# Four more raw weight places, another order of the second feed-forward block, bank-by-bank norm sums, and 26 identity matmuls

## The diff under test

Four more raw places lie over key and value tiles that the compression has finished with, and are filled as soon as it has. The second feed-forward block's stream order has gu two steps ahead of down (before: one). At the output projection and the last down step, the last two units are done bank by bank, so that bank 4 is complete before bank 5; ScalarE's squares and VectorE's products follow per bank. The input of the second feed-forward block is formed as sig * scale + u_tok from products prepared during attention, and h_tok is updated afterwards. Identity matmuls (14, 4 and 8, of 128x128) are put in front of three turns. The diff, cut (tile placement and counters left out):

```diff
-RAWS, MORE = 3, 8
+RAWS, MORE = 3, 12
-FFN2_STEPS = [("gu", 0)] + [x for t in range(ITERS) for x in ([("gu", t + 1)] if t < LAST else []) + [("down", t)]]
+FFN2_STEPS = [("gu", 0), ("gu", 1)] + [x for t in range(ITERS) for x in ([("gu", t + 2)] if t + 2 < ITERS else []) + [("down", t)]]
...
+    w_more = [place(f"w_more{i}", [P, 4, UNIT], F32, at0) for i, at0 in enumerate([f_at, x_at, more_at])]
...
+            sp.wait_ge(w1_used, 2 * NW1)
+            for u in range(RAW_MORE + RAWS, RAW_MORE + RAWS + 4):
+                sp_load(sp, u)
...
                 if v == len(BOTH):
+                    pe_.wait_ge(rb_kept, 3)
+                    for _ in range(14):
+                        pe_.matmul(PS[:, norm_bank(4), 0:P], ident[:, :], ident[:, :], start=True, stop=True)
                     tiles_together(range(v, v + LATER_TOGETHER))
...
-    FFN2_EVENTS.update({FFN2_AT["gu", t + 1] + (1 if t > 0 else -1) + SLOTS: ("split", t) for t in range(LAST)})
+    FFN2_EVENTS.update({FFN2_AT["gu", t + 1] + (1 if t > 2 else 2) + SLOTS: ("split", t) for t in range(LAST)})
...
-            def bank_squares(r, done, scaled):
-                tok_square(r, PS[:, 4, :], 0, HALF, 0, done)
-                tok_square(r, PS[:, 5, :], HALF, HALF, 1, (tok_scaled, scaled))
+            def bank_squares(r, nth, done):
+                tok_square(r, PS[:, 4, :], 0, HALF, 0, (first_bank_done, nth))
+                tok_square(r, PS[:, 5, :], HALF, HALF, 1, done)
...
+                if it == 2:
+                    dve.wait_ge(gains_loaded, 16)
...
+                    dve.tensor_tensor(u_tok[:, :], h_tok[:, :], early_gains[:, 2, :], ALU.mult).then_inc(gains_joined, 1)
+                    dve.wait_ge(gains_joined, 1)
+                    dve.tensor_tensor(early_gains[:, 2, :], early_gains[:, 1, :], early_gains[:, 2, :], ALU.mult).then_inc(gains_joined, 1)
...
-            gained(early_gains[:, 1, :], 1)
+            gained(sig, early_gains[:, 2, :], 0, 1)
             join_squares(MIX_NORM, 2)
+            gained(sig, early_gains[:, 2, :], 1, 2)
+            scale = tok_reciprocal(MIX_NORM)
...
+                dve.scalar_tensor_tensor(u_tok[:, cols], sig[:, cols], scale, u_tok[:, cols], ALU.mult, ALU.add).then_inc(u_tok_ready, 1)
+            for b in range(2):
+                gained(t_tok, early_gains[:, 1, :], b, 2)
             lo_set(2)
             lo_set(3)
+            residual(scale, 4)
...
+            def bank_by_bank(units, x):
+                for u in units:
+                    pe_.wait_ge(lo_ready, rounded(u))
+                for bank in (4, 5):
+                    for i, u in enumerate(units):
+                        mm = moving(u, x[i], (bank,), ((bank - 4) * HALF,), False, i == len(units) - 1)
+                        if bank == 5:
+                            mm.then_inc(unit_used, 1)
+                    if bank == 4:
+                        mm.then_inc(first_bank_done, 1)
...
+            for _ in range(4):
+                pe_.matmul(PS[:, 0, 0:P], ident[:, :], ident[:, :], start=True, stop=True)
             turn_set(2, u_tok, (u_tok_ready, 1))
...
-                        if t >= 1 and j == 1:
+                        if t >= 1 and j == (2 if t <= 3 else 1):
                             turn_h2(t - 1)
...
+                    if t == LAST - 1:
+                        turn_h2(LAST)
+                    if t == LAST:
+                        bank_by_bank([u0, u0 + 1], [[x[:, t % 2, c * P:(c + 1) * P] for x in (h2_hi, h2_lo)] for c in range(2)])
+                        continue
...
+            for _ in range(8):
+                pe_.matmul(PS[:, 1, 0:P], ident[:, :], ident[:, :], start=True, stop=True)
             turn_set(4, h_tok, (tok_h, 3))
```

More of the change, by code:

```diff
@@ L326, in build @@
     kwT = over_h.take("kwT", [P, WINW])
+    gk_at = over_h.at
     gk = over_h.take("gk", [P, PAIRS, SEQ])
@@ L364, in build @@
     kend = over_u.take("kend", [P, NT, PAIRS * P])
-    assert over_u.at == more_at + 4 * MORE // 2 * UNIT
-    w_more = [place("w_more0", [P, MORE // 2, UNIT], F32, x_at), place("w_more1", [P, MORE // 2, UNIT], F32, more_at)]
+    assert over_u.at == more_at + 4 * 4 * UNIT
+    w_more = [place(f"w_more{i}", [P, 4, UNIT], F32, at0) for i, at0 in enumerate([f_at, x_at, more_at])]
+    assert MORE == 4 * len(w_more)
     early_gains = over_u.take("early_gains", [P, len(EARLY_GAINS), D])
+    over_q = Region(over_u.at, u_end)
     qz = over_u.take("qz", [P, HEADS, 2, P])
@@ L376, in build @@
     sig = over_prob.take("sig", [P, D])
[L379 to L383, removed]
+    t_hi = over_q.take("t_hi", [P, KC, P], F32R)
+    t_lo = over_q.take("t_lo", [P, KC, P], F32R)
+    over_gk = Region(gk_at, gk_at + 4 * PAIRS * SEQ)
+    t_tok = over_gk.take("t_tok", [P, D])
+    u_tok = over_gk.take("u_tok", [P, D])
     over_g = Region(g_at, x_at + 4 * KC * SEQ)
@@ L425, in build @@
     mask_rounded = sem("mask_rounded")
-    gains_loaded, late_loaded, p_loaded = sem("gains_loaded"), sem("late_loaded"), sem("p_loaded")
+    gains_loaded, gains_joined, late_loaded, p_loaded = sem("gains_loaded"), sem("gains_joined"), sem("late_loaded"), sem("p_loaded")
     p_hi_ready, p_lo_ready = sem("p_hi_ready"), sem("p_lo_ready")
@@ L436, in build @@
     turned, t_hi_ready, t_lo_ready = sem("turned"), sem("t_hi_ready"), sem("t_lo_ready")
-    unit_used, e_kept = sem("unit_used"), sem("e_kept")
+    unit_used, first_bank_done, e_kept = sem("unit_used"), sem("first_bank_done"), sem("e_kept")
     tok_squared, tok_joined, tok_rms, tok_rstd, tok_scaled, tok_h, u_tok_ready = (
@@ L455, in raw @@
         i = raw_slot(u)
-        return w_raw[:, i, :] if i < RAWS else w_more[(i - RAWS) // (MORE // 2)][:, (i - RAWS) % (MORE // 2), :]
+        return w_raw[:, i, :] if i < RAWS else w_more[(i - RAWS) // 4][:, (i - RAWS) % 4, :]
     def loads_to(u):
@@ L1779, in _ @@
             sp.wait_ge(go_done, 1)
-            for u in range(RAW_MORE + RAWS, RAW_MORE + RAWS + MORE // 2):
+            for u in range(RAW_MORE + RAWS + 4, RAW_MORE + RAWS + 8):
                 sp_load(sp, u)
             sp.wait_ge(pv_done, len(KEY_TILES))
-            for u in range(RAW_MORE + RAWS + MORE // 2, RAW_MORE + RAWS + MORE):
+            for u in range(RAW_MORE + RAWS + 8, RAW_MORE + RAWS + MORE):
                 sp_load(sp, u)
@@ L1887, in _ @@
             round_to(U_OUT + SLOTS + 2, U_OUT + KC + SLOTS - 2)
-            bank_squares(MIX_NORM, used(U_OUT + KC), 1)
+            bank_squares(MIX_NORM, 1, used(U_OUT + KC))
             tok_sqrt(MIX_NORM, (tok_joined, 1))
@@ L1923, in _ @@
             act.activation(tok_stat[:, 1, PLE_NORM + 1:PLE_NORM + 2], eps[:, 0:1], ACT.Sqrt)
-            bank_squares(FFN2_NORM, used(U_GATE), 3)
+            bank_squares(FFN2_NORM, 2, used(U_GATE))
             tok_sqrt(FFN2_NORM, (tok_joined, 2), doubled=True)
@@ L1964, in join_squares, with gained, residual @@
                    .then_inc(tok_joined, 1)
-            def gained(gain, squared):
-                dve.tensor_tensor(t_tok[:, HALF:D], PS[:, 5, :], gain[:, HALF:D], ALU.mult).then_inc(tok_scaled, 1)
+            def gained(to, gain, b, squared):
+                cols = slice(b * HALF, (b + 1) * HALF)
                 dve.wait_ge(tok_squared, squared)
-                dve.tensor_tensor(t_tok[:, 0:HALF], PS[:, 4, :], gain[:, 0:HALF], ALU.mult).then_inc(tok_scaled, 1)
-            def residual(r, nth, after_half=None):
-                scale = tok_reciprocal(r)
+                dve.tensor_tensor(to[:, cols], PS[:, 4 + b, :], gain[:, cols], ALU.mult).then_inc(tok_scaled, 1)
+            def residual(scale, nth):
                 dve.wait_ge(tok_scaled, nth)
@@ L1979, in residual @@
                     dve.scalar_tensor_tensor(h_tok[:, cols], t_tok[:, cols], scale, h_tok[:, cols], ALU.mult, ALU.add).then_inc(tok_h, 1)
-                    if after_half is not None:
-                        after_half(b)
             def sum_branches(x):
@@ L2053, in _ @@
                                       gla_causal[:, :].unsqueeze(1).to_broadcast([P, HEADS, P]), ALU.mult).then_inc(a_masked, 1)
+                if it == 2:
+                    dve.wait_ge(gains_loaded, 16)
+                    dve.wait_ge(qz_ready, 5)
+                    dve.wait_ge(v_act, owner_rank(V_AT["h", 0]))
+                    dve.wait_ge(v_dve, owner_rank(V_AT["h", 1]))
+                    dve.tensor_tensor(u_tok[:, :], h_tok[:, :], early_gains[:, 2, :], ALU.mult).then_inc(gains_joined, 1)
+                    dve.wait_ge(gains_joined, 1)
+                    dve.tensor_tensor(early_gains[:, 2, :], early_gains[:, 1, :], early_gains[:, 2, :], ALU.mult).then_inc(gains_joined, 1)
                 if 4 <= it < 8:
@@ L2084, in _ @@
                 dve_rest(dve, u)
-            dve.wait_ge(*used(U_OUT + KC))
-            gained(early_gains[:, 1, :], 1)
+            dve.wait_ge(gains_joined, 2)
+            gained(sig, early_gains[:, 2, :], 0, 1)
             join_squares(MIX_NORM, 2)
-            def ffn2_input(b):
```

(34 more changed lines are left out.)

## The computation

```python
# x: [1, 1024, 1024] fp32, d_ff = 2816; g_*: RMS-norm gains
h = x + 0.5 * rmsnorm(swiglu(rmsnorm(x, ffn1_pre_g)), ffn1_post_g)
proj = rmsnorm(h, mix_pre_g) @ w_in               # q, k, v and gates of two mixers
mix = concat([nsa(proj), gla(proj)]) @ w_out      # block-sparse attention, gated linear attention
h = h + rmsnorm(mix, mix_post_g)
f = (silu(u @ wg) * (u @ wu)) @ wd                # u = rmsnorm(h, ffn2_pre_g)
h = h + 0.5 * rmsnorm(f, ffn2_post_g)
e = p @ ple_proj
h = h + rmsnorm(e * sigmoid(h @ ple_gate), ple_post_g)
```

## The kernel as it stood

| what | value |
|---|---|
| median of 3 runs | 1079.91 us |
| profiled execution: time / span of its slowest core | 1077.09 us / 1075.3 us |
| PE busy, share of the span | 1038.5 us, 97% |
| DVE busy | 731.7 us, 68% |
| ACT busy | 427.9 us, 40% |
| mean granted TensorE clock, slowest core | 0.988 |
| HBM read | 106.76 MB |
| slowest core, 880 to 900 us: DMA share / DVE busy | 0.11 / 7.35 us |
| slowest core, 960 to 980 us: DMA share / DVE busy | 0.98 / 19.94 us |

### Profiler output for the unedited kernel

One profiled execution on the slowest core, in us unless ns is written; L12 is line 12 of the kernel. 1 busy time (PEld: TensorE's weight loads), 2 busy tenths in 40 slices (PEclk: granted clock), 3 DMA queues, 4 the chain that ended last, 5 costly groups with the idle time before them and its releaser, 6 DMA issues. The chain is left out here.

```text
span 1075.3 us, 12997 instructions; the slowest of 8 cores (1066.6 to 1075.3 us)
## 1 busy us (share of the span) xinstructions
PE 1038.5 (97%) x4908; PEld 851.5 (79%) x4908; DVE 731.7 (68%) x1106; ACT 427.9 (40%) x684; POOL 3.6 (0%) x18
## 2 busy tenths in 40 slices
PE   7999999999999999999999999989999999989985
PEld 6878888888888888888888888867897866868765
DVE  5896856667575867667585757887613535789875
ACT  6663223232323223232323134542313446487774
POOL 0000000000000000000000000000000000000000
PEclk9999999999999999999999999998999999999997
DMA  8112111121111111121211115101542142799990
GB/s 256 40 40 79 59 40 59 40 79 40 55 44 59 59 42 57 50 69 40 73 34 51 59 59 183 72 0 66 178 155 98 40 123 79 237 298 328 330 331 21
DMA packets 32573, 108.12 MB, mean 101 GB/s; under 512 B 3688, under 2 KB 4480, under 8 KB 32256
## 3 DMA queue, kind: packets, MB, share of 16 engines
q1 hardware_dynamic: 32368, 107.25, 31.1%
q10 hardware_dynamic: 144, 0.05, 0.0%
HBM read 106.76 MB, written 0.52 MB: 100 GB/s over the span
## 5 line engine op out<-in xcount | busy, mean ns | idle before, releaser
L841 PE MATMUL PS<-x_op,r_hi 128*128 128x512 f32 x1120 | 344.8, 389 | 0.0
L841 PEld LDWEIGHTS PS<-x_op,r_hi 128*128 128x128 f32 x1120 | 210.2, 188 | 43.7
L841 PE MATMUL PS<-x_op,r_lo 128*128 128x512 f32 x560 | 217.8, 389 | 0.0
L863 PE MATMUL PS<-h_hi,r_hi 128*128 128x512 f32 x352 | 138.0, 392 | 0.8 <-ACT fT L951 0.5
L863 PE MATMUL PS<-h_lo,r_hi 128*128 128x512 f32 x352 | 137.7, 391 | 0.0
L863 PE MATMUL PS<-h_hi,r_lo 128*128 128x512 f32 x352 | 137.7, 391 | 0.0
L969 DVE TENSOR_TENSOR fT<-fT,PS 128x512 f32<-128x512 f32 x160 | 105.8, 682 | 36.6 <-PE PS L863 36.6
L841 PEld LDWEIGHTS PS<-x_op,r_lo 128*128 128x128 f32 x560 | 105.1, 188 | 21.8
L540 ACT ACTIVATE r_hi<-w_raw 128x512 fp32r<-128x512 f32 x108 | 66.7, 622 | 101.6 <-PE PS L863 87.5
L540 ACT ACTIVATE r_hi<-s_raw 128x512 fp32r<-128x512 f32 x80 | 49.2, 626 | 91.3 <-PE PS L863 33.6
L863 PEld LDWEIGHTS PS<-h_hi,r_hi 128*128 128x128 f32 x352 | 66.4, 189 | 15.8 <-ACT fT L951 0.9
(11 more groups left out here) (334 smaller groups left out, 1663.3 us busy)
## 6 DMA issues: line engine op xcount, KB each, us to landing
w_raw<-in_weights SPq DMA_DIRECT2D x116, 512.0 KB, 3.8
w_more<-in_weights SPq DMA_DIRECT2D x56, 512.0 KB, 12.5
xT<-in_xt SPq DMA_DIRECT2D x2, 2048.0 KB, 14.3
w<-in_cmp_w SPq DMA_DIRECT2D x16, 256.0 KB, 4.0
x_first<-in_xt SPq DMA_DIRECT2D x7, 512.0 KB, 11.4
early_gains<-in_early_gains SPq DMA_DIRECT2D x1, 1536.0 KB, 8.9
late_gains<-in_late_gains SPq DMA_DIRECT2D x1, 1024.0 KB, 12.5
w_raw<-in_weights SPq DMA_DIRECT2D x4, 128.0 KB, 5.7
```

Source lines behind the costliest of these rows:

```text
L841: mm = pe_.matmul(PS[:, bank, :], a, b, start=(OPENS[i] and j == 0 and s == 0), stop=(j == PAIRED - 1 and s == 2), skip_group_check=True)
L863: mm = pe_.matmul(PS[:, ring[r % 4], :], a, b, start=(c == 0 and s == 0), stop=(c == 1 and s == 2))
```

## On the chip

The edit saved 0.92% of the run time.

The changed kernel took 1067.56 us (median of 7 runs, 1065.99 to 1071.3) against 1077.46 us before (7 runs): a ratio of 0.9908, 95% interval 0.9886 to 0.993. That is faster by 0.9%, within the 2% of the forecast and inside its range; 1064 us was forecast. Some executions of every kernel take longer, with a lower granted clock on some cores; the medians here count them, the ratios don't. The profiled execution took 1066.34 us, with a span of 1064.6 us on its slowest core, core 1.

The account below looks back on a forecast made before the run. TensorE was taken to bound the kernel nearly everywhere, held up by the weight stream in the last stages. Gains of 5.5 + 2.2 + 2 + 4 = 13.7 us, less about 1 us, took 1077 to 1064 us, range 1056 to 1073.

Parts of the forecast that it names:

- the stream's deficit and the places' lead: Second feed-forward block: weight stream falls behind TensorE; four more units loaded in idle DMA time put it 6.1 us ahead.
- the order would help too: Second feed-forward block: running gu two steps ahead takes h and its split out of TensorE's way; no separate size given.
- the waits: Second feed-forward block: of TensorE's 6.9 us waiting for h_lo and h, 5 to 6 us come back, 5.5 summed.
- a fall of the clock behind one of them: After the h wait, 1043 to 1047 us: the half-speed clock costs 2 us, which goes with its wait.
- VectorE as the next limit: Second feed-forward block: VectorE, busy 18.49 of 20 us, becomes the next limit and keeps part of the 6.9 us.
- the identity matmuls at the first and the last turn: After the first wait and the last norm: matmuls inside waits may keep 2.4 GHz; 4 of 6 us counted.
- The norm chains: Before the block and at the last norm: one product and one residual update fewer shrink waits about 1.5 and 0.7 us.
- two VectorE products in attention: Attention: two added VectorE products of 128x1024 give back about 1 us of the gain.

## Afterwards

### Why the prediction was right, and where its terms were off

**The main cause.** The second feed-forward block was held by its weight stream, and four more raw places, filled before the block, put the stream ahead. The block went from 100.7 to 94.2 us (median of the cores). With the four places taken away again and everything else of the change kept, it took 100.9 us; with the places kept and the old order of the steps, 94.9 us. So the places alone give 5.8 us, and the new order adds 0.7 us once they are there; without them the new order gives nothing, since its waits gather at one turn (3.3 us on one core) and the clock falls behind that wait on all eight cores, for 1.7 us on most. The prediction had the stream's deficit and the places' lead as its mechanism, and that is what the runs show. That the order would help too was right only for these 0.7 us. The prediction counted 5.5 us for the waits and 2 us for a fall of the clock behind one of them. On the slowest core of the trace before, which had that fall and 103.7 us for the block, the two together were worth 9.5 us; on the median core, without the fall, 6.5 us.

**VectorE as the next limit**, which was to keep a part of the gain, wasn't reached: it was busy 18.44 of 20 us, but TensorE was busy all 20, and the chain there is TensorE's alone.

**The clock.** The prediction took 4 of 6 us for the identity matmuls at the first and the last turn. Without all 26 of them the stage behind the first turn took 147.4 us in place of 146.0, the gate 13.3 in place of 11.2, and the stretch from the block's last matmul to the gate 6.2 in place of 5.3: 1.4 + 2.1 + 0.9 = 4.4 us; over the six cores that weren't at 0.81 in the block it is 1.2 + 1.9 + 1.3 us, the same sum. Right in kind and size. The four at the middle turn have no fall to the clock's 0.50 to prevent, as none was seen there, and take 0.6 us. Without them the block took 95.1 us on those six cores in place of 94.2, so the 0.6 us may come back there; that isn't shown, as no run took the four away alone.

**The norm chains** were the mis-sized term. By dropping one product and a residual update from them, 1.5 us were to be gained in front of the block and 0.7 us behind it, 2.2 us. From the output projection to the block it went from 19.3 to 18.9 us (18.3 without the identity matmuls), and from the block's last matmul to the gate from 5.6 to 5.3 us: 0.7 us in all. Two things ate a part of the rest. The identity matmuls themselves fill a wait that had become short: the four took 0.89 us. And at the last norm ScalarE wasn't free when bank 4 was done. Its timeline in the changed kernel, core 1:

```profile
1038.04 1.28 ACT L1933 ACT_TABLE_LOAD   x1
1039.34 0.20 ACT L1933 ACTIVATE tok_stat<-eps 128x1 f32<-128x1 f32 x1
1039.44 0.58 ACT L1827 ACTIVATE squares_out<-PS 128x512 f32<-128x512 f32 x1
...
1040.02 0.58 ACT L1827 ACTIVATE squares_out<-PS 128x512 f32<-128x512 f32 x1
```

TensorE finished bank 4 near 1038.2 us and bank 5 near 1039.6 us, but a load of the activation table ran until 1039.3 us, so the first square started only as TensorE was ending its last matmul. From the start of that matmul to the turn of h_tok it took 3.2 us, against 3.5 us before. The table load was there before too, and ended 0.6 us before TensorE's last matmul did; finishing one bank earlier put it in the way. The Trainium skill ("ScalarE activation tables: per-element evaluation and per-set limits", "What a function is on this engine") puts a load at 1283 ns, and the trace agrees with 1.28 us.

**What goes back.** The prediction gave 1 us to two VectorE products in attention. That step failed: they cost nothing. With them in place attention takes 52.4 us, as before, as soon as the early loads are moved. What went back was another thing, which the prediction missed. The issuing of the four early loads is the last thing that SyncE does in its block of the program, and the next block starts, on TensorE too, only when it is done: 0.41 to 0.45 us behind the last issue, on all eight cores. So TensorE waited 1.9 to 2.5 us at the switch in place of 1.0, and on five of eight cores the granted clock then fell to 0.50 (1.2 GHz) after that idle time, which made attention 54.0 us in place of 52.4. With the same loads issued later, within attention, all eight cores waited 1.0 us and took 52.4 us, and the block stayed at 94.2 us. That is 1 to 3 us a core; that 1 us stood in the sum for something else is luck.

**The whole.** 12.7 us were forecast net, and the kernel gained 9.9. By the medians of the cores' stages: 6.5 us in the block (7.5 forecast with its clock), 1.9 in the gate, 0.7 around the norms (2.2 forecast), against 1.6 given back in attention. In the stage before attention little is left (146.3 to 146.0 us): the fall behind the first turn had cost 1.7 to 2.8 us on every core, the longer switch takes 1.2 us back, and falls between 775 and 830 us, on five cores after the change and on four before, take most of the rest. The cores differ by such falls by several us, and the slowest one sets the time, so the stages' 7.8 us and the kernel's 9.9 us needn't agree.

**How far it carries.** On another chip, where the granted clock was 0.81 over much of the block, the block took 104.7 us in the changed kernel and 104.8 us without the places and the order, and the changed kernel was the worse of the two (ratio to the kernel before 0.9965, 0.9935 to 0.9995, against 0.992, 0.9898 to 0.9942). On that chip the places gained nothing; they pay only while TensorE outruns the stream.

What stays open: why four issues take 1.9 us on one core and 2.5 us on another, whether moving them makes the whole kernel faster by more than the chips differ, and what starts the falls of the clock between 775 and 830 us, which hit different cores in each execution.

### What to carry to other kernels

Compare a stage's time for a unit on the DMA engines with that on TensorE: where the stream is the slower by a little, bytes that are loaded before the stage are worth about their load time (6.1 us by this kernel's rows, 5.8 us measured), and reordering the small work is worth little beside it. Don't let the engine that issues such loads be the last to finish a block of the program, since all the others wait for it, and count on the loads only at the clock at which TensorE really outruns the stream. When a chain is split so that a part starts earlier, look at what its engine is doing at the new start; a table load that was hidden may be in the way.

### What the runs showed of the hardware

- The next block of the program starts on the engines together: 1.03 us after TensorE's last matmul where TensorE was last, and 0.41 to 0.45 us after SyncE's last issue of a load where SyncE was. Four issues of 512 KB each took SyncE 1.9 to 2.5 us. That the DMA engines were full isn't the reason: they were so at a wait of 1.0 us too. The longer wait came on every core, and the clock fell behind it on five of eight.
- Identity matmuls of 128x128 into a PSUM bank that isn't in use kept the granted clock at 1.00 across a wait that without them brought it to 0.50 on all eight cores.
- Besides 1.00 and 0.50 the granted clock showed a third level, 0.81, over most of a stage, and it came to cores in pairs; at it, the block took 104.7 us in place of 94.2 us.
